# Three side norms: the eight squared tiles added on GpSimd ahead of one ones product on TensorE

### Which function is being tuned?

```python
def rmsnorm(x, g):
    xf = x.astype(jnp.float32)
    xf = xf * lax.rsqrt(jnp.mean(xf * xf, axis=-1, keepdims=True) + EPS)
    return xf.astype(x.dtype) * g

def second_block(x, c, ctx, ...):
    for layer in range(DEPTH):
        last = layer == DEPTH - 1
        ...
        h_lat = rmsnorm(x, norm1_g[layer]) * (1 + sc1) + sh1
        ...
        h_ctx = rmsnorm(ctx, norm1_g[layer]) * (1 + csc1) + csh1
        ...
        x = x + g1 * mix_lat
        x = x + g2 * channel_mixer(rmsnorm(x, norm2_g[layer]) * (1 + sc2) + sh2, layer, ...)
        if not last:
            ctx = ctx + cg1 * mix_ctx
            ctx = ctx + cg2 * channel_mixer(rmsnorm(ctx, norm2_g[layer]) * (1 + csc2) + csh2, layer, ...)
    return rmsnorm(x, final_g)
```

### Which lines change?

GpSimd adds the eight squared tiles of each side norm in place: 1024 columns onto 1024, then 512 onto 512, then 256 onto 256. It waits for all eight squares of the norm and signals `side_folded`. TensorE waits for this signal and multiplies the ones tile with the first tile alone. The folds of norms 1 and 2 stand in GpSimd's program ahead of stage c1, that of norm 0 behind its squares. Beside this, the semaphore of the identity's load at the start is merged with that of the tokens (`x_in`, now waited for at 48).

```diff
+            def fold(e, o):
+
+                pool.wait_ge(side_squares, KT * e + KT)
+                for w in (4 * T, 2 * T, T):
+                    last = nc.gpsimd.tensor_tensor(o[:, 0:w], o[:, 0:w], o[:, w:2 * w], ALU.add)
+                    if w > T:
+                        pool.drain()
+                last.then_inc(side_folded, 1)
+
...
             for inst, l, full in MIXES:
+                if inst == "c1":
+                    for e in (1, 2):
+                        fold(e, TT[:, :, :].rearrange("p k t -> p (k t)"))
                 if full:
...
                                                     ALU.mult).then_inc(side_squares, 4)
+                        fold(0, G[:, :])
                     pool.wait_ge(dve_to_pool, heard.next("dve_to_pool"))
...
             def side_sum(e, o):
-                for k in range(KT):
-                    pe.wait_ge(side_squares, KT * e + k + 1)
-                    last = f32(o, ones[:, :], TT[:, k, :] if e else G[:, k * T:k * T + T], k == 0, k == KT - 1)
-                last.then_inc(side_sums, 1)
+                pe.wait_ge(side_folded, e + 1)
+                f32(o, ones[:, :], TT[:, 0, :] if e else G[:, 0:T]).then_inc(side_sums, 1)
...
-            pe.wait_ge(ident_in, 16)
-            pe.wait_ge(x_in, 32)
+            pe.wait_ge(x_in, 48)
...
-            act.dma_start(ident[:, :], A["k_ident"]).then_inc(ident_in, 16)
+            act.dma_start(ident[:, :], A["k_ident"]).then_inc(x_in, 16)
```

More of the change, by code:

```diff
@@ L281, in program @@
         ctx_in, ctx_keys = sem("ctx_in"), sem("ctx_keys")
-        ident_in, x_in, gains_in, x_turned, x_squared, vectors_turned, params_taken, c_turned, c_copied = (
-            sem(n) for n in ("ident_in", "x_in", "gains_in", "x_turned", "x_squared", "vectors_turned", "params_taken", "c_turned", "c_copied"))
+        side_folded = sem("side_folded")
+        x_in, gains_in, x_turned, x_squared, vectors_turned, params_taken, c_turned, c_copied = (
+            sem(n) for n in ("x_in", "gains_in", "x_turned", "x_squared", "vectors_turned", "params_taken", "c_turned", "c_copied"))
         rows_weighed, rows_high, rows_split, scattered, tokens_final, tokens_squared, mean_ready, root_ready, out_ready = (
```

### What does the profiler show before the change?

How to read it: one execution, slowest core, us unless ns; L and a number is a source line. 1 busy time by engine, 2 the same in 40 slices (tenths; PEclk the granted TensorE clock), 3 DMA queues, 4 the chain that set the end, 5 groups by cost and what they waited for, 6 DMA issues and landing times.

```text
span 3034.5 us, 50775 instructions
## 1 busy us (share of the span) xinstructions
PE 2942.7 (97%) x18789; PEld 2575.1 (85%) x18789; DVE 2207.9 (73%) x2981; ACT 1722.3 (57%) x2379; POOL 60.5 (2%) x94
## 2 busy tenths in 40 slices
PE   8999999999989999999999999999989999999998
PEld 7989788899878879888889888997978888888887
DVE  6667666666777656666576766775678999999998
ACT  4446553544655445445444444455468788878886
POOL 2000000000000000000000000000000000000000
PEclk9999999999999999999999999999999999999999
DMA  8864465786536584466286775745559999999999
GB/s 247 276 183 139 134 185 185 253 277 183 158 119 184 159 274 122 136 167 168 75 249 179 224 237 178 224 110 150 167 188 364 363 356 364 367 359 361 363 362 336
DMA packets 664465, 692.13 MB, mean 228 GB/s; under 512 B 22830, under 2 KB 518145, under 8 KB 663008
## 3 DMA queue, kind: packets, MB, share of 16 engines
q1 hardware_dynamic: 658432, 665.06, 68.4%
q0 software_dynamic: 5712, 24.54, 2.2%
q10 hardware_dynamic: 144, 0.07, 0.0%
HBM read 684.86 MB, written 4.72 MB: 227 GB/s over the span
## 4 chain that ended last, share of the span: by engine, by line
PE 88%; DVE 6%; ACT 3%; issue 2%; DMA 0%; DVEq 0%; POOL 0%; ACTq 0%; SPq 0%
PE W L679 35%; PE ACC L679 20%; PE W L774 15%; PE W L775 8%; PE W L672 4%; PE ACC L672 3%; DVE wlo L1866 1%; ACT whi L1379 1%; PE ACC L988 1%; PE W L1198 1%; DVE R L1885 1%; PE ACC L1189 0%; DVE TT L1892 0%; DVE HB L1888 0%; DVE gs L1954 0%
## 5 line engine op out<-in xcount | busy, mean ns | idle before, releaser
L1866 DVE TENSOR_TENSOR wlo<-raw,whi 128x1024 fp32r<-128x1024 f32 (+3 forms) x681 | 764.6, 1143 | 359.4 <-ACT whi L1379 357.4
L1379 ACT ACTIVATE whi<-raw 128x1024 fp32r<-128x1024 f32 (+3 forms) x681 | 655.2, 985 | 49.8 <-PE W L679 32.0
L2375 DVE TENSOR_TENSOR wlo<-raw,whi 128x1024 fp32r<-128x1024 f32 x528 | 617.7, 1221 | 44.2 <-ACT whi L1735 35.3
L774 PE MATMUL W<-HB,whi 128*128 128x512 f32 x1760 | 635.8, 403 | 14.1 <-DVE HB L1888 14.0
L1735 ACT ACTIVATE whi<-raw 128x1024 fp32r<-128x1024 f32 x528 | 547.5, 1060 | 95.6 <-PE W L679 52.1
L775 PE MATMUL W<-HB,wlo 128*128 128x256 f32 x1760 | 497.1, 282 | 0.0
L679 PE MATMUL W<-HB,whi 128*128 128x256 f32 x2592 | 482.8, 288 | 14.3 <-DVE HB L1888 8.1
L679 PE MATMUL W<-whi,HB 128*128 128x512 f32 (+1 forms) x1664 | 478.8, 373 | 5.0 <-issue 3.6
L679 PEld LDWEIGHTS W<-HB,whi 128*128 128x128 f32 x2592 | 409.4, 194 | 23.9 <-issue 12.8
L774 PEld LDWEIGHTS W<-HB,whi 128*128 128x128 f32 x1760 | 333.3, 189 | 103.6 <-issue 19.7
L1449 ACT ACTIVATE sg<-gs 128x256 f32<-128x256 f32 x132 | 55.1, 418 | 597.8 <-DVE gs L1954 597.8
(11 more groups left out here) (457 smaller groups left out, 4034.3 us busy)
## 6 DMA issues: line engine op xcount, KB each, us to landing
raw<-in_moe_w_gate SPq DMA_DIRECT2D x183, 512.0 KB, 5.3
raw<-in_moe_w_up SPq DMA_DIRECT2D x180, 512.0 KB, 5.3
raw<-in_ffn_w_in SPq DMA_DIRECT2D x176, 512.0 KB, 3.9
raw<-in_moe_w_down SPq DMA_DIRECT2D x176, 512.0 KB, 5.4
raw<-in_w_in SPq DMA_DIRECT2D x105, 512.0 KB, 4.7
raw<-in_ffn_w_out SPq DMA_DIRECT2D x88, 512.0 KB, 3.6
scratch<-in_w_mod SPq DMA_DIRECT2D x60, 512.0 KB, 7.3
raw<-in_mix_w_in SPq DMA_DIRECT2D x48, 512.0 KB, 3.8
```

What stands on the lines that cost most here:

```text
L774: mm(o, wh[:, w], both(k), start=k == 0, stop=False, skip_group_check=True)
L1379: A_(whi[:, g % SPLIT, 0:LONG[g]], raw[:, g % RAW, 0:LONG[g]], ACT.Copy).then_inc(weight_high, 1)
L1866: V.tensor_tensor(wlo[:, g % RAW, 0:LONG[g]], raw[:, g % RAW, 0:LONG[g]], whi[:, g % SPLIT, 0:LONG[g]].bitcast(F32), ALU.subtract).then_in ...
L2375: V.tensor_tensor(wlo[:, g % RAW, :], raw[:, g % RAW, :], whi[:, g % SPLIT, :].bitcast(F32), ALU.subtract).then_inc(weight_split, 1)
```

### How fast was the old version?

| what | before |
|---|---|
| median of three runs | 3037.21 us |
| the profiled execution's span | 3034.5 us |
| TensorE matmul (PE) busy | 2942.7 us, 97% |
| VectorE (DVE) busy | 2207.9 us, 73% |
| ScalarE (ACT) busy | 1722.3 us, 57% |
| GpSimd (POOL) busy | 60.5 us, 2% |
| chain that ended last, by engine | PE 88%, DVE 6%, ACT 3%, issue 2% |
| GpSimd's squares for norm 0 (128 x 1024 each) | two, 1427.67 to 1431.44, mean 1.91 us |
| ScalarE's last square of norm 1 | starts 1648.28, takes 0.40 us |
| GpSimd's DMA reload of `kept`, issue to landing | 6.1 to 7.5 us |

### Did it help?

New time over old: 0.9977, so close to no change.

The changed kernel takes 3028.64 us (median of 6 runs, 3026.25 to 3032.5) against 3038.42 us for the kernel before in the same comparison (3035.46 to 3041.67). The ratio is 0.9977, 95% interval 0.9967 to 0.9986. That is 7.0 us less by the ratio (4.3 to 10.0) and 9.8 us less by the medians. The profiled spans are 3034.5 us before and 3026.9 us after.

A forecast was written before the change was run, and what follows sets the result against it. The prediction took TensorE to bound the kernel where the change acts. Removing 14 records at each of three norms, 9.2 us in all, gave 3037.2 - 9.2 = 3028.0 us, range 3025.5 to 3031.5.

The forecast's parts named there:

- The main cause: At each of three side norms TensorE loses 14 of 16 product records at 0.22 us: 3.1 us per norm, 9.2 in all.
- The parts behind norm 0: After the attention of x0, the transposes wait for nothing of VectorE in those 3 us; they and their followers move up.
- the spectrum's reload: Behind norm 0, GpSimd's reload stays at 1463.95 and lands by 1471.5, before VectorE needs it at about 1474.8.
- The fold's length: GpSimd's adds of 1024, 512 and 256 columns take about 1.9 + 1.0 + 0.5 = 3.4 us, say 4 with drains.
- The margin ahead of TensorE: In ffc, squares end at 1648.7 and products start at 1657.1, so the fold fits with over 4 us to spare.
- The danger: GpSimd's folds stretch VectorE's splits or end late; each norm costs about 4 us, time about 3040 us; no separate chance given.

### Why the total came out as forecast, and which steps missed

**The main cause held.** The changed kernel takes 3028.64 us; 3028.0 was forecast, within 3025.5 to 3031.5. Each of the three side norms (sums of squares for the stage that follows) lost 14 of 16 product records on TensorE, which was busy without a break there. The forecast gave 3.1 us for each; 3.02 was measured at all three places (3.26 us to 0.24 in both feed-forward stages, 3.55 to 0.53 behind the attention), 9.06 us in all. With the folds kept and eight products put back the kernel took 3035.63 us, ratio 0.9995 (0.9986 to 1.0004), so the products are what was paid for, not their waits. With only the start-up wait merged it took 3036.81 us, ratio 1.0002: no part of the gain that can be seen. With the norm behind the attention folded alone it took 3034.84 us, with the two others (and an early drain) 3031.33, with all three 3028.64. That is 2.4, 5.9 and 9.8 us below the kernel before in the same comparison, about 3 us for each norm. The gain as a whole is known less well than its parts in the trace: 9.8 us by the medians, 7.0 by the ratio, with an interval of 4.3 to 10.0. That the time came within 0.6 us of the forecast is therefore partly luck.

**The parts behind norm 0 moved up, as forecast.** The transposes follow the product at once, and the spectrum's reload on GpSimd did not stop what comes behind: VectorE's first multiplication with the spectrum starts 14.33 us after the norm's first product (1478.42), where it was 17.35 (1477.92 in the kernel before), so all 3.02 us reached it.

**The fold's length was mis-sized.** The fold is GpSimd's three adds in place of the products. The forecast took 3.4 us for it, about 4 with the drains, from a square of 1024 columns at 1.91 us. In the first feed-forward stage (ffc) it took 5.24 us (1648.82 to 1654.06), and behind the attention 10.06, with the gap told next in it. The square takes both inputs from one tile; the add of two different parts took 2.35 us for 1024 columns behind the attention, where VectorE read PSUM at that time, and 2.83 in ffc, beside VectorE's splits in SBUF. Why the square is the shorter one, no run shows. The Trainium skill, "GPSIMD Engine Reference", section "3.1 Elementwise — side-by-side cycle accounting", gives 4497 ns for an add of 2048 fp32 columns; half of it, 2.25 us, is an estimate for 1024, and the trace's 2.35 us agrees. The margin ahead of TensorE was therefore 3.13 us, not over 4.

**A one-time cost was not seen.** GpSimd's first drain in the program left it idle for 5.55 us. It fell behind the attention, where the fold still ended 19 us ahead of its product. With norm 0 left unfolded this gap moved to ffc: TensorE waited 2.93 us, the mean granted clock fell to 0.90 in the stretch around the wait, and the kernel took 3037.21 us, no faster than before. One drain more, placed right behind that norm's squares, brought it to 3031.33 us.

**The danger was real, with another size.** The forecast named folds that stretch VectorE or end late as the way to a slower kernel, at about 3040 us. VectorE was stretched in the change too: its low part of the hidden tile took 2.63 us beside the fold, against 0.42 elsewhere. It cost nothing, as TensorE waited for nothing there. With two more GpSimd operations in each fold TensorE waited 3.4 and 3.3 us, and the kernel took 3036.57 us.

What stays open: the pair of profiled executions differs by 7.6 us, not 9.06. The one of the changed kernel reached the norm behind the attention 3.52 us later, with 5.6 us of waits for `w_mod` loads against 1.8. In five variants whose TensorE does the same up to there these waits were 0.9 to 4.2 us, so that part varies between executions. Behind the norms it gained about 2 us more than the folds give, 1.5 of them where the granted clock fell in the kernel before and not in the changed one. Whether that comes from the change is not shown.

### What carries over to other kernels?

Where TensorE is busy without a break, sums over several tiles that it makes with a ones tile can be folded by an idle engine first; the gain is the products removed, read from the start-to-start distance of their records. Compare the end of the fold with the product's start, and measure the fold from adds of two different inputs, beside the engines that will run with it. Look for the first use of anything on an engine, such as a drain, and let it happen where there is slack: here one early drain was worth 5.9 us (3037.21 to 3031.33), of which the trace shows about 4.6 (a wait of 2.9 and 1.7 at the lower clock).

### What did the hardware show that was not expected?

**A first drain on GpSimd.** The gap of about 5.5 us came once, with the first drain of the program. In the kernel before it stood at the first gather of the experts, and after the change it is gone from there. GpSimd's timeline there, kernel before and then changed kernel:

```profile
2316.58 0.18 POOL L661 TENSOR_TENSOR row_index<-row_index,plan 128x1 int32<-128x1 int32 x1 [84.76 <-ACT row_index L1759]
2323.41 1.44 POOL L663 DMA_INDIRECT gscratch<-tokens_kept,row_index  x1 [6.65 <-issue]
```

```profile
2309.17 0.18 POOL L675 TENSOR_TENSOR row_index<-row_index,plan 128x1 int32<-128x1 int32 x1 [84.78 <-ACT row_index L1770]
2310.53 1.66 POOL L677 DMA_INDIRECT gscratch<-tokens_kept,row_index  x1 [1.18 <-issue]
```

A drain stands between the two instructions, and the idle time fell from 6.65 to 1.18 us. This is no part of the gain: with the folds kept and eight products put back the gap was gone from there too (1.19 us), and the kernel took 3035.63 us. What GpSimd does in the gap no run showed. The Trainium skill, "GPSIMD Engine Reference", section "2.1 Instruction dispatch", tells of about 6 us for loading code at the first call of a freshly loaded kernel (there, a routine of GpSimd), with no instruction in the profile. The 5.55 us and the empty row agree in size; that the first drain is such a call is not shown.

**VectorE and GpSimd hold each other up.** VectorE's timeline beside the fold of norm 1, changed kernel:

```profile
1648.16 1.23 DVE L1877 TENSOR_TENSOR wlo<-raw,whi 128x1024 fp32r<-128x1024 f32 x1 [1.43 <-ACT whi L1390]
1649.30 2.63 DVE L1969 TENSOR_TENSOR hlo<-hd,hhi 128x256 fp32r<-128x256 f32 x1
1651.85 0.68 DVE L1965 TENSOR_REDUCE us<-W 128x256 f32<-128x512 f32 x1
1652.57 0.89 DVE L1992 TENSOR_TENSOR hd<-sg,us 128x256 f32<-128x256 f32 x1
```

The second takes 0.42 us elsewhere; beside GpSimd's add of 1024 columns (1648.82 to 1651.65) it ended only 0.28 us after that (1651.93). The other way round, GpSimd's add began while VectorE's first was running (1648.16 to 1649.39), and took 2.83 us, 0.48 more than the 2.35 behind the attention. The sum of halves, which reads PSUM, kept its 0.68 us. By the Trainium skill, "SBUF — State Buffer", section "Who interferes with whom", an instruction of VectorE with two inputs in SBUF contends with a GpSimd instruction that reads SBUF, and the later one waits until the other is done. The trace agrees: 2.63 us with two SBUF inputs, 0.68 unchanged with its input in PSUM.

**A wait can cost more than itself, but not always.** With two more GpSimd operations in each fold TensorE waited 3.4 us in ffc and ran at 1.2 GHz for a while behind it (mean granted clock 0.76 over 14 us), which cost about 2.6 us more; in ffx it waited 3.3 us, and the clock stayed at 1.00. With the norm behind the attention left unfolded the wait of 2.9 us in ffc came with about 1.7 us more. In the kernel before, a wait of only 1.64 us, up to 2192.68, was followed by a low clock (mean 0.83 from 2190 to 2200 us, about 1.7 us more); the same wait in the changed kernel, up to 2186.74, was not (1.00 from 2180 to 2200). In these rows the length of the wait alone does not tell the price.
